# First layer's gate and up stage: seven-product form from feature tile 3 instead of 4

## What was changed

One constant: tiles 0 to 2 are plain, and tiles 3 to 21 take the seven-product form (before: 0 to 3 and 4 to 21).

```diff
-PLAIN = 4
+PLAIN = 3
```

## What the kernel has to compute

```python
def swiglu(x, w_gu, w_dn):
    gate, up = jnp.split(x @ w_gu, 2, axis=-1)
    return (jax.nn.silu(gate) * up) @ w_dn

# layer 0, after attention; xp: prompt tokens, xs: sample tokens
xp = xp + swiglu(rms_norm(xp, g_ffn[l]), w_gate_up[l], w_down[l])
xs = xs + swiglu(rms_norm(xs, g_ffn[l]), w_gate_up[l], w_down[l])
```

## The kernel as it stood

| | before |
|---|---|
| time, median of 3 runs (lowest to highest) | 1024.01 us (1023.79 to 1026.58) |
| profiled execution: its time / span of its slowest core | 1022.95 us / 1021.2 us |
| PE busy | 985.5 us, 97% |
| DVE busy | 616.4 us, 60% |
| ACT busy | 459.1 us, 45% |
| POOL busy | 220.4 us, 22% |
| chain that ended last, PE's share | 92% |
| its costliest PE lines: L1753 (plain slabs), L1933 (seven products) | 42%, 21% |

### Profiler output for the unedited kernel

The page is one execution under the profiler, slowest core; times in us unless marked ns, Lnnn a source line. Parts: engine busy times, 40 slices in busy tenths (PEclk is TensorE's granted clock), DMA queues, the critical chain, the costliest instruction groups (busy, mean ns, idle before and its releaser), DMA issues.

```text
span 1021.2 us, 17430 instructions; the slowest of 8 cores (1017.2 to 1021.2 us)
## 1 busy us (share of the span) xinstructions
PE 985.5 (97%) x7035; PEld 942.6 (92%) x7035; DVE 616.4 (60%) x964; ACT 459.1 (45%) x777; POOL 220.4 (22%) x198
## 2 busy tenths in 40 slices
PE   5999999999999999999999999999999997999996
PEld 5897888799999999999999999999999686999996
DVE  6475565644597853477743677544426535788763
ACT  7534545443444541155421344434316445666652
POOL 0043232201211000000000000024218522455572
PEclk9999999999999999999999999999999999899998
DMA  6710010112243522122232222222867302577760
GB/s 190 231 53 21 22 43 22 42 43 83 73 119 96 177 83 83 42 83 86 83 101 83 74 92 78 74 79 83 248 239 235 107 2 88 174 251 253 228 206 28
DMA packets 33761, 112.17 MB, mean 110 GB/s; under 512 B 4450, under 2 KB 5986, under 8 KB 33394
## 3 DMA queue, kind: packets, MB, share of 16 engines
q1 hardware_dynamic: 33298, 108.13, 34.0%
q0 software_dynamic: 384, 2.93, 0.8%
HBM read 107.42 MB, written 8.03 MB: 113 GB/s over the span
## 4 chain that ended last, share of the span: by engine, by line
PE 92%; DVE 4%; issue 1%; POOL 1%; ACT 1%; DMA 1%; DVEq 0%; SPq 0%; ACTq 0%
PE PS L1753 42%; PE PS L1933 21%; PE PS L2007 12%; PE PS L2008 5%; PE PS L1847 2%; PE PS L1863 2%; PE PS L1831 2%; POOL SA L733 1%; PE PS L2063 1%; PE PS L2067 1%; PE PS L2068 1%; DMA RAW<-in_w_kA 1%; PE PS L2085 1%; DVE PTA L1371 1%; PE PS L2095 1%
## 5 line engine op out<-in xcount | busy, mean ns | idle before, releaser
L588 DVE TENSOR_TENSOR WL<-RAW,WH 128x1024 fp32r<-128x1024 f32 (+1 forms) x129 | 167.2, 1300 | 81.6 <-ACT WH L873 81.2
L873 ACT CAST WH<-RAW 128x1024 fp32r<-128x1024 f32 (+1 forms) x142 | 145.5, 1027 | 150.7 <-PE PS L1753 87.1
L1753 PE MATMUL PS<-XH,WH 128*128 128x324 f32 (+1 forms) x448 | 104.3, 314 | 12.1 <-DVE XL L1273 12.1
L1753 PE MATMUL PS<-XL,WH 128*128 128x324 f32 (+1 forms) x448 | 101.9, 309 | 0.0
L1753 PE MATMUL PS<-XH,WL 128*128 128x324 f32 (+1 forms) x448 | 101.8, 309 | 0.0
L1753 PEld LDWEIGHTS PS<-XH,WH 128*128 128x128 f32 x448 | 75.3, 191 | 20.4 <-issue 19.0
L1443 DVE TENSOR_TENSOR X<-PS,X 128x648 f32<-128x648 f32 x32 | 26.6, 833 | 92.9 <-PE PS L1753 92.9
L698 POOL COPY SQS<-SQ 128x648 f32<-128x648 f32 x2 | 1.5, 726 | 376.3 <-ACT SQ L896 376.3
L1753 PE MATMUL PS<-HH,WL 128*128 128x324 f32 x352 | 80.8, 311 | 0.0
L1753 PE MATMUL PS<-HL,WH 128*128 128x324 f32 x352 | 80.8, 311 | 0.0
L1753 PE MATMUL PS<-HH,WH 128*128 128x324 f32 x352 | 80.6, 310 | 0.0
(11 more groups left out here) (271 smaller groups left out, 2337.3 us busy)
## 6 DMA issues: line engine op xcount, KB each, us to landing
RAW<-in_w_gu SPq DMA_DIRECT2D x88, 512.0 KB, 4.3
RAW<-in_w_dn SPq DMA_DIRECT2D x32, 448.0 KB, 4.0
RAW<-in_w_dn SPq DMA_DIRECT2D x16, 512.0 KB, 3.7
RAW<-in_w_qB SPq DMA_DIRECT2D x12, 512.0 KB, 9.1
RAW<-in_w_qA SPq DMA_DIRECT2D x8, 512.0 KB, 5.8
RAW<-in_w_oA SPq DMA_DIRECT2D x8, 512.0 KB, 3.5
X<-in_xq SPq DMA_DIRECT2D x8, 324.0 KB, 9.1
XLOW<-in_xlow SPq DMA_DIRECT2D x8, 256.0 KB, 8.1
```

The source lines that it names most:

```text
L588: engine.tensor_tensor(lo, source(item), hi.bitcast(F32), ALU.subtract).then_inc(S[sem], 1)
L873: nc.scalar.copy(split(item)[0], source(item)).then_inc(S["wh"], 1)
L1753: ins = mm(PS[:, b + c, 0:width], w[:, k * P:(k + 1) * P], x[:, k, a:a + width], start=(k == 0 and n == 0), stop=(k == nk - 1 and n == 2))
```

## A guess before measuring

The prediction took TensorE to bound the first layer's feed-forward and summed -1.8 (matmuls) + 5.1 (wait) + 3.2 (half clock) - 1.0 (stall) = +5.5 us, 1029.5 us. It predicted 1029.3 us, range 1025.8 to 1031.3.

## Measured

Slower: a run takes 1.2% more time than it did.

| | before | after |
|---|---|---|
| time, median of 5 runs (lowest to highest) | 1024.01 us (1023.79 to 1032.22) | 1038.12 us (1035.22 to 1044.16) |
| ratio, after to before, 95% interval | | 1.0122 (1.0083 to 1.0162) |
| profiled execution: its time / slowest span | 1022.95 / 1021.2 us | 1038.12 / 1036.3 us |
| spans of the eight cores, lowest to highest, mean | 1017.2 to 1021.2, 1019.9 us | 1023.2 to 1036.3, 1029.3 us |
| PE busy | 985.5 us | 993.9 us |

The kernel is slower by 14.1 us; the whole interval of the ratio lies above 1, and the time lies above the range that was predicted. Two things stand in the table beside the time: the mean core lost 9.4 us, and the cores, which lay within 4 us of each other, now spread over 13 us. In one run of the five after (1044.16 us) three cores of one die ran longer at a lower granted clock, and the ratio is taken without it.

What follows compares the result with a forecast made beforehand.

Steps and rivals of the forecast that it cites:

- -1.8 us for the matmuls: Tile 3, first layer's feed-forward: 84 matmuls in place of 96, 12 fewer at about 0.149 us each, -1.8 us.
- the wait at tile 3: Tile 3's first product waits for VectorE's read of tile 2's up slab, from 311.5 to 316.6 us: +5.1 us.
- The clock: Behind the wait at tile 3, 6.5 us at 1.2 in place of 2.4 GHz, +3.2 us; if it holds, 1026.3 us.
- the stall of 1.00 us: TensorE's stall at 346.35 us in the seven-product tiles should go as VectorE gets level, -1.0 us.
- The forecast of +5.5 us: Whole kernel: sum of -1.8, +5.1, +3.2 and -1.0 us, giving 1029.5 us; slower by over 0.3% had chance 0.74.
- The range: Whole kernel's time: 1025.8 to 1031.3 us around a predicted 1029.3 us.

Runs made afterwards that it cites:

- both edits: Change as made with bank sets swapped and the 2 MB copy issued 8 slabs later, against the kernel before: ratio 1.0034 (0.9999 to 1.0069), median 1032.2 us.
- the last experiments: On a chip with level cores, against the kernel before: change with copy moved and sets swapped, ratio 1.0034; change with copy alone moved, ratio 1.0024.

## Looking back

### Why the prediction was wrong

**The cause.** Taking away the fourth plain tile saved 12 matmuls and brought TensorE to the seven-product form before the other engines were ready for it. The mean core lost 8.1 us between the first layer's attention and its last seven-product matmul (447.6 to 455.7 us). It is made up of -1.8 us for the matmuls, +5.3 us of waiting at tile 3, about +2.2 us of half clock behind that wait, and about +2.6 us at tile 5 for a weight slab that lay behind a 2 MB copy in the DMA queue, with the half clock that followed on four cores. The sum of 8.3 is a little above the measured 8.1, since two of the kernel before's own cores waited for that slab too. The edits act on the waits one by one: with the copy issued 8 slabs later the wait at tile 5 was gone and the median core went from 1029.5 to 1025.7 us; with the bank sets swapped as well the wait at tile 3 fell to 3.0 us and the median core to 1023.2. The kernel before had 1020.5 us beside these two, and 1020.2 us in the profile beside the change as made, so the runs can be compared. The other 1.3 us of the mean core's 9.4, and most of what the time lost beyond it, is a half-clock stretch of two cores in the second layer's attention (below).

**The wait at tile 3: right.** The prediction said that tile 3's first product falls on banks that tile 2's up slab has just filled, that VectorE reads that slab some 5.1 us after TensorE is done, and that TensorE stands still for so long. It was 5.3 us on all eight cores, and VectorE's read began at 315.73 us where 315.8 was forecast. The -1.8 us for the 12 matmuls came too: the plain tile took 14.1 us, one more seven-product tile takes 12.3. But the bank is only the place where VectorE's backlog is paid: with the two bank sets swapped (and the copy issued later), the first two products ran at once and the third waited 2.96 us for the first input sum.

**The clock: right in kind, too dear.** A stretch of 6.5 us at 1.2 GHz, +3.2 us, was taken over from a place in the second layer. The stretch came on all eight cores, and about as long as forecast; but it began while TensorE was still waiting, and what passed in the wait cost nothing. On core 7 the clock was at 0.57 in the window 315 to 316 us and at 0.52 from 321 to 322, which puts its fall near 315.1 and its rise near 322.0, some 6.8 us in all; the matmuls began at 316.81:

```profile
315.00:316.00 1.00, 0.00 (x0) 0.00 (x0) 1.00 (x2) 1.00 (x2) 0.00 (x0) 0.57 0.00 0
316.00:317.00 1.00, 0.19 (x1) 0.22 (x2) 1.00 (x2) 1.00 (x2) 0.00 (x0) 0.50 0.39 37
321.00:322.00 1.00, 1.00 (x5) 1.00 (x5) 0.00 (x0) 1.00 (x2) 0.00 (x0) 0.52 0.00 0
```

The first 24 matmuls took 5.5 to 6.4 us on the eight cores in place of 3.73, +2.1 in the mean. With the copy moved the seven-product tiles took 350.0 us; 335.4 or 335.5 before, the value of six cores, and 12.3 for one more tile (84 matmuls at 0.147) make 347.7, so the clock cost 2.2 us. The Trainium skill, "TensorE: Matmul & The Clock Gate", Part 1, says that an idle array falls back to 1.2 GHz and that activity releases it again. The traces here agree behind waits of 5.3 us and 3.0 us (clock at 0.50), and a wait of 1.74 us left it at 1.00; but in the second layer's attention the clock also fell to 0.50 with TensorE shown busy throughout, and there the rule does not fit what was measured.

**"VectorE gets level meanwhile, so the stall of 1.00 us should go": this step failed.** The stall was to give back 1.0 us. It stayed, at 1.00 us, in the second seven-product tile as before. It does not hang on an old backlog but on a chain that starts afresh when the first seven-product tile ends its product P7: weight sums, four low parts, the hidden tile. VectorE came to it with idle time in hand, and the chain took the same 8.2 us as before. VectorE's rows after (core 7, start and end of the chain), then before (core 4):

```profile
330.14 0.50 DVE L1517 SCALAR_TENSOR_TENSOR HF<-PS,XC 128x324 f32<-128x324 f32 x1 [1.22 <-PE PS L1933]
...
338.37 0.48 DVE L1497 SCALAR_TENSOR_TENSOR HF<-PS,GS 128x324 f32<-128x324 f32 x1
```

```profile
336.50 0.49 DVE L1517 SCALAR_TENSOR_TENSOR HF<-PS,XC 128x324 f32<-128x324 f32 x1 [0.53 <-PE PS L1933]
...
344.72 0.48 DVE L1497 SCALAR_TENSOR_TENSOR HF<-PS,GS 128x324 f32<-128x324 f32 x1
```

**What the sum left out: the DMA queue.** The prediction put the queue at nothing, and it cost about 2.6 us. The copy of 2 MB is tied to the issue of tile 6's first slab, and that issue to the release of tile 4's buffers. Before, tile 4's slabs were made ready while tile 3 ran in the plain form, the copy went out at 327.1 us (core 4), and the slab right behind it was wanted 15 us later. After, tile 4's slabs are made ready inside the seven-product tile 3, the copy goes out at 336.2 us (core 7), and the slab is wanted 10.3 us later, at 346.5; ScalarE had it at 353.4. The slab itself was no slower than before: it landed 12.0 to 18.8 us after its issue on the eight cores before, and 12.4 to 17.6 after. So some cores had no slack left in the kernel before already: on four of them ScalarE waited for this slab, and on two TensorE stood still for 2.85 and 1.40 us where the prediction read 1.00 us on core 4. After, TensorE waited 1.1 to 2.6 us for it on six of the eight cores, four of which then ran at half clock near 355 us. The seven-product tiles took 352.6 us in the mean and 350.0 with the copy moved, on all cores without this wait. The Trainium skill, "DMA: Bandwidth & Descriptors", Queues, rings and completion order, says that each DMA engine takes the descriptors of one ring in order; the trace agrees in that the slab right behind the copy took 16.5 us to land and the two after it 9.7 and 10.6 us (core 7), where all four around the place had a median of 5.1 us with the copy moved (core 4).

**What was summed for one core was read as the time of eight.** The forecast of +5.5 us was a sum for one core; the mean core came out at +9.4 us and the time at +14.1. The difference is the slowest core, 1.3 us above the mean core in the profile before and 7.0 after: cores 1 and 7 ran at 0.50 for some 14 us in the second layer's attention, where nothing was changed, and took 62.9 and 64.5 us for it instead of 56.6 to 58.2 us, which put them at 1033.9 and 1036.3 us. No profiled core before had this. It needs neither the wait at tile 5 nor the missing fourth plain tile: with the copy moved and the bank sets swapped four of eight cores had it, and with four plain tiles and the bank sets swapped one core had it. How often a core strays differs between kernels whose code there is identical: 4 us or more above the kernel's own median core were 20 of 144 cores before, 7 of 80 with the copy moved, 25 of 72 with both edits, and 7 of 32 in the change as made. So the kernel before strays as well, and that its three runs known at the time of the prediction (1023.8 to 1026.6 us) hid it may be luck: on the chip of the last experiments its median time was 1028.0 us. Eleven of its 20 stray cores were 9 to 12 us above, at a mean clock of 0.98 in place of 0.993; over 1030 us that is an estimated 26 us more at half clock, longer than the stretch of 14 us. No trace was taken of one of them, but with the bank sets swapped a core stood at 0.50 from 850 to 870 us, without a break. Why the clock falls there on some cores and not on others stays open.

**The range.** Its upper end, 1031.3 us, is 7.3 us above before. It allowed for no second wait and no spread between the cores, and the mean core's +9.4 us alone is past it. That the time would get worse was forecast rightly, and for a reason that held, the wait at tile 3.

### What to carry to other kernels

When a stage that hides preparation is cut short, price every queue that the stage fed, not only the engine that is nearest: here VectorE's backlog was read to a tenth of a microsecond, and a bulk copy pinned to a slab number was not looked at, although the slab behind it had 15 us of slack, took 12 to 19 us to land, and was late already on four of eight cores; the change cut the slack to 10.3 us. A near miss of this kind shows only when all cores are read, and not one. A wait on one resource may be the same backlog seen at another place, so swap the resource before blaming it: the swap brought 5.3 us down to 3.0 and no further. A half-clock stretch costs only the part of it in which the engine has work: of some 6.8 us here, 2.2 us were lost and not 3.2. And with eight cores the time is that of the unluckiest: look at the spread of the cores' spans and clocks before turning a sum for one core into a time.

### What the runs showed of the hardware

- With the bank sets swapped and the copy moved, a wait of TensorE of 2.96 us was followed by a granted clock of 0.50 on all eight cores; how long it lasted differed by core. On core 4 the clock was at 0.75 in the window 319 to 321 us, on core 1 still at 0.50 in 321 to 323.
- The length of the wait alone did not decide it. In the change as made, waits of 2.1 to 2.6 us at tile 5 were followed by 0.50 on four of four cores and waits of 1.1 and 1.5 us on none of two; but in the kernel before a wait of 2.85 us (core 0, tile 5) left the clock at 1.00 in every window from 342 to 354 us.
- The clock can fall while PE shows as busy without a gap: in the second layer's attention, with matmuls of 16 to 256 columns, many of them on 64 rows by 32 columns of the array, core 7 stood at 0.50 from 845 to 855 us with 5.00 of 5 us busy. Other cores ran the same matmuls at 1.00.
- A slab of 512 KB that follows a DRAM to DRAM copy of 2 MB in the same queue lands late by more than its own time: 16.5 us from issue to landing for the first behind it (core 7), in place of a median of 5.1 us with the copy moved (core 4).
